# First scales and shifts both from TensorE rows, loads reordered, output scaled in place, first blocks waiting one by one

### What is the reference?

```python
cond_lat = silu(c)[:, None, :]; cond_ctx = silu(c_ctx)[None, None, :]
m_lat = split(cond_lat @ ada_w[i] + ada_b[i], 6, axis=-1)     # shift, scale, gate, ...
m_ctx = split(cond_ctx @ ada_w[i] + ada_b[i], 6, axis=-1)
a_lat = h_lat * (1 + m_lat[1]) + m_lat[0]                     # then @ ret_w_in
a_ctx = h_ctx * (1 + m_ctx[1]) + m_ctx[0]
...
return x * rsqrt(mean(x * x, -1) + eps) * g_final             # rms_norm_2
```

### Which lines change?

- All eight shift blocks join the eight scales in the row weights: eight parts instead of six. Parts 0 and 1 share one semaphore, and part 0 waits for both. Part 7 reuses bank 4. The four "ada" blocks leave the front of SyncE's plan.
- The latents are loaded first on SyncE's queue. The context tokens and the broadcast conditioning are loaded when the scales are made, ahead of the third weight block. The SiLU of the broadcast conditioning moves behind the latents' modulation on ScalarE.
- The final norm scales in place in `h_lat`; nothing waits for a store but the end.
- `first_blocks` waits for each block's split and its bank just before its first matmul, not for all blocks first.

```diff
-ROW_PARTS, ROW_BLOCKS, SHIFT_ROWS = 6, 2, 4
+ROW_PARTS, ROW_BLOCKS = 8, 2
...
     def _build(self):
-        for b in range(SHIFT_ROWS, KD):
-            self._ada(0, b)
...
-            T.wait_ge(s["w_used"], sched.item_of(sched.products[numbers[-1]][1]) + 1)
-            for n in numbers:
-                if sched.former[n] is not None:
-                    by, count = sched.evicted[sched.former[n]]
-                    T.wait_ge(s[f"{by}_evicted"], count)
             for k in range(KD):
                 T.wait_ge(*ready(LAT)(k))
-                for o, slot in places:
+                for n, (o, slot) in zip(numbers, places):
+                    if k == 0:
+                        T.wait_ge(s["w_used"], sched.item_of(sched.products[n][1]) + 1)
+                        if sched.former[n] is not None:
+                            by, count = sched.evicted[sched.former[n]]
+                            T.wait_ge(s[f"{by}_evicted"], count)
...
             for i in range(ROW_PARTS):
-                T.wait_ge(s[f"loaded_row_w{i}"], 16)
+                T.wait_ge(s[f"loaded_row_w{max(i, 1)}"], 16 if i > 1 else 32)
+                if i == ROW_PARTS - 1:
+                    T.wait_ge(s["rows_copied"], 1)
...
             at_once(modulate(LAT))
+            A.wait_ge(s["loaded_cond"], 16)
+            activation(cond[:, :], cond[:, :], ACT.Silu).then_inc(s["silu_cond"], 1)
             bg.append(modulate(CTX))
...
         activation(cond_cols[:, :, :], cond_cols[:, :, :], ACT.Silu).then_inc(s["silu_cond"], 1)
-        A.wait_ge(s["loaded_cond"], 16)
-        activation(cond[:, :], cond[:, :], ACT.Silu).then_inc(s["silu_cond"], 1)
         for i in range(4, ROW_PARTS):
             load_rows(i)
-        nc.scalar.dma_start(h_lat[:, :, :], a["x"]).then_inc(s[f"loaded_x{LAT}"], 16)
-        nc.scalar.dma_start(h_ctx[:, :, :], a["ctx"]).then_inc(s[f"loaded_x{CTX}"], 16)
...
-                if k >= 2 and stored:
-                    V.wait_ge(s[f"stored_out{k % 2}"], 16 * (k // 2))
-                elif k >= 2:
+                if k >= 2 and not stored:
                     V.wait_ge(s["x_lo"], X_BASE[name, LAT] + k - 1)
-                scalar_tensor_tensor(tmp[:, k % 2, 0:NLAT], H[LAT][:, k, :], vc(gain, k), total[LAT],
+                dst = h_lat[:, k, :] if stored else tmp[:, k % 2, 0:NLAT]
+                scalar_tensor_tensor(dst, H[LAT][:, k, :], vc(gain, k), total[LAT],
                                      ALU.mult, ALU.mult).then_inc(s["rms_scaled"], 1)
...
         def retention():
-            for b in range(SHIFT_ROWS, KD):
-                use_item()
+            use_item()
+            use_item()
+            finish_chunk(0, 0, banks[3][:, 2 * KD:4 * KD].rearrange("p (k g) -> p k g", g=2), s["scales"], 1)
             finish_chunk(0, 1, banks[3][:, 0:2 * KD].rearrange("p (k g) -> p k g", g=2), s["scales"], 1)
...
-        nc.sync.dma_start(cond[:, :], a["cond"].partition_broadcast(P)).then_inc(s["loaded_cond"], 16)
+        nc.sync.dma_start(h_lat[:, :, :], a["x"]).then_inc(s[f"loaded_x{LAT}"], 16)
         for i, (kind, *item) in enumerate(sched.plan):
+            if i == 2:
+                S.wait_ge(s["scales"], 1)
+                nc.sync.dma_start(h_ctx[:, :, :], a["ctx"]).then_inc(s[f"loaded_x{CTX}"], 16)
+                nc.sync.dma_start(cond[:, :], a["cond"].partition_broadcast(P)).then_inc(s["loaded_cond"], 16)
...
             S.wait_ge(s["rms_scaled"], RMS_BASE["final"] + k + 1)
-            nc.sync.dma_start(out[:, k, :], tmp[:, k % 2, :]).then_inc(s[f"stored_out{k % 2}"], 16)
-        for i in range(2):
-            S.wait_ge(s[f"stored_out{i}"], 16 * (KD // 2))
+            nc.sync.dma_start(out[:, k, :], h_lat[:, k, :]).then_inc(s["stored_out"], 16)
+        S.wait_ge(s["stored_out"], 16 * KD)
```

More of the change, by code:

```diff
@@ L370, in program @@
     m = Map(nc, PHASE, END)
-    row_w = m.sb("row_w", [P, KD + SHIFT_ROWS, D])
+    row_w = m.sb("row_w", [P, 2 * KD, D])
     rows_of = [tmp[0:2, i // 2, i % 2 * 2 * P:(i % 2 + 1) * 2 * P] for i in range(4)] + [
-        total[LAT][0:2, i * 2 * P:(i + 1) * 2 * P] for i in range(2)]
-    row_bank = (4, 5, 6, 7, 0, 1)
+        total[LAT][0:2, i * 2 * P:(i + 1) * 2 * P] for i in range(2)] + [total[CTX][0:2, :], cond[0:2, 0:2 * P]]
+    row_bank = (4, 5, 6, 7, 0, 1, 2, 4)
     m = Map(nc, PHASE, END)
@@ L809, in first_rows @@
             mm.then_inc(s["scales"], 1)
-            for i in range(4):
-                freed[row_bank[i]] = [(s["rows_copied"], i + 1)]
+            for bank in (4, 5, 6, 7):
+                freed[bank] = [(s["rows_copied"], ROW_PARTS)]
             freed[3] = [(s["modulation"], mod_count(0, 1))]
@@ L1626, in load_rows @@
             blocks = slice(ROW_BLOCKS * i, ROW_BLOCKS * (i + 1))
-            nc.scalar.dma_start(row_w[:, blocks, :], w["ada_rows_0"][blocks].rearrange("b p k -> p b k")).then_inc(s[f"loaded_row_w{i}"], 16)
+            nc.scalar.dma_start(row_w[:, blocks, :], w["ada_rows_0"][blocks].rearrange("b p k -> p b k")).then_inc(s[f"loaded_row_w{max(i, 1)}"], 16)
         nc.scalar.dma_start(cond_cols[:, :, :], a["cond_cols"]).then_inc(s["loaded_cond_cols"], 16)
@@ L1702, in modulation_block @@
             weights["last_dot"] = i + 1
-            if layer == 0 and b == KD - 1:
-                finish_shifts(i)
-            elif b % KD == KD - 1:
+            if b % KD == KD - 1:
                 c = b // KD
                 finish_chunk(layer, c, mod[layer][:, KD * c:KD * c + KD, :], s["w_used"], i + 1)
[L1709 to L1715, removed]
-            use_item()
[L1717 to L1721, removed]
         def finish_chunk(layer, c, src, sem, count):
@@ L2776 @@
            **{f"ada_{l}": np.ascontiguousarray(f["ada_w"][l].T).reshape(6 * KD, P, D) for l in range(2)},
-           "ada_rows_0": np.concatenate([_blocks(f["ada_w"][0][:, D:2 * D]), _blocks(f["ada_w"][0][:, 0:SHIFT_ROWS * P])])}
+           "ada_rows_0": np.concatenate([_blocks(f["ada_w"][0][:, D:2 * D]), _blocks(f["ada_w"][0][:, 0:D])])}
     for n, w2 in enumerate((f["ffn_w2"][0], f["ffn_w2"][1], f["w_down_2"][0])):
```

### Where does the old version spend its time?

How to read it: one execution, slowest core, us unless ns; L and a number is a source line. 1 busy time by engine, 2 the same in 40 slices (tenths; PEclk the granted TensorE clock), 3 DMA queues, 4 the chain that set the end, 5 groups by cost and what they waited for, 6 DMA issues and landing times.

```text
span 3064.8 us, 36911 instructions
## 1 busy us (share of the span) xinstructions
PE 2952.6 (96%) x15064; PEld 2380.5 (78%) x15064; DVE 1486.4 (48%) x2227; ACT 1018.0 (33%) x1667; POOL 287.4 (9%) x379
## 2 busy tenths in 40 slices
PE   7999999999899999999999999998988999999998
PEld 4877788777788888878877778886766688878886
DVE  5657342316755554265555633337555544443333
ACT  3232222213521221255554422224374433332222
POOL 0210010102310000015330200001000000000000
PEclk9999999999999999999999999999999999999999
DMA  6324222111243443112211244322222133323332
GB/s 245 106 66 148 76 65 58 35 31 57 94 136 122 131 124 110 58 47 71 53 52 45 79 128 138 97 89 77 78 69 62 58 87 98 107 86 96 97 97 75
DMA packets 82234, 271.99 MB, mean 89 GB/s; under 512 B 11407, under 2 KB 14777, under 8 KB 81408
## 3 DMA queue, kind: packets, MB, share of 16 engines
q1 hardware_dynamic: 72432, 243.30, 26.2%
q0 software_dynamic: 7280, 16.68, 1.9%
q10 hardware_dynamic: 2352, 9.63, 0.8%
HBM read 267.36 MB, written 8.95 MB: 90 GB/s over the span
## 4 chain that ended last, share of the span: by engine, by line
PE 86%; DVE 6%; ACT 5%; DMA 2%; issue 1%; POOL 0%; DVEq 0%; ACTq 0%
PE bank L645 25%; PE bank L646 24%; PE bank L648 21%; PE bank L650 3%; PE bank L850 3%; PE bank L938 2%; PE bank L928 1%; PE bank L824 1%; PE bank L825 1%; DMA row_w<-in_ada_rows 1%; DVE small L2130 1%; DVE w_lo L1688 1%; PE bank L956 1%; PE bank L675 1%; ACT w_hi L1134 1%
## 5 line engine op out<-in xcount | busy, mean ns | idle before, releaser
L645 PE MATMUL bank<-x_lat_hi,w_hi 128*128 128x512 f32 x2064 | 837.1, 406 | 9.5 <-DVE w_lo L1688 5.7
L646 PE MATMUL bank<-x_lat_lo,w_hi 128*128 128x512 f32 x2064 | 808.4, 392 | 0.0
L1688 DVE TENSOR_TENSOR w_lo<-w_raw,w_hi 128x1024 fp32r<-128x1024 f32 (+3 forms) x410 | 473.3, 1155 | 598.7 <-ACT w_hi L1134 597.8
L648 PE MATMUL bank<-x_lat_hi,w_lo 128*128 128x512 f32 x1802 | 705.6, 392 | 0.0
L1134 ACT ACTIVATE w_hi<-w_raw 128x1024 fp32r<-128x1024 f32 (+3 forms) x410 | 400.7, 978 | 430.7 <-PE bank L650 370.6
L645 PEld LDWEIGHTS bank<-x_lat_hi,w_hi 128*128 128x128 f32 x2064 | 389.7, 189 | 119.2 <-issue 38.4
L646 PEld LDWEIGHTS bank<-x_lat_lo,w_hi 128*128 128x128 f32 x2064 | 390.2, 189 | 76.6 <-issue 4.8
L648 PEld LDWEIGHTS bank<-x_lat_hi,w_lo 128*128 128x128 f32 x1802 | 339.9, 189 | 73.5
L645 PE MATMUL bank<-x_ctx_hi,w_hi 128*128 128x256 f32 x896 | 267.9, 299 | 5.2 <-DVE x_ctx_lo L1760 3.2
L646 PE MATMUL bank<-x_ctx_lo,w_hi 128*128 128x256 f32 x896 | 255.2, 285 | 0.0
L648 PE MATMUL bank<-x_ctx_hi,w_lo 128*128 128x256 f32 x780 | 222.2, 285 | 0.0
(11 more groups left out here) (402 smaller groups left out, 4009.4 us busy)
## 6 DMA issues: line engine op xcount, KB each, us to landing
w_raw<-in_w SPq DMA_DIRECT2D x180, 512.0 KB, 3.6
w_raw<-in_ada SPq DMA_DIRECT2D x84, 512.0 KB, 4.3
w_raw<-in_in SPq DMA_DIRECT2D x62, 512.0 KB, 3.6
w_raw<-in_ret_in SPq DMA_DIRECT2D x48, 512.0 KB, 3.6
w_raw<-in_na_qkv SPq DMA_DIRECT2D x24, 512.0 KB, 3.7
w_raw<-in_w SPq DMA_DIRECT2D x24, 384.0 KB, 3.0
w_raw<-in_ret_out SPq DMA_DIRECT2D x32, 256.0 KB, 2.6
row_w<-in_ada_rows ACTq DMA_DIRECT2D x6, 1024.0 KB, 19.4
```

Of the source, the lines that this page charges most:

```text
L645: matmul(o, hi, x[0][:, k, :], start=k == 0, stop=False)
L646: matmul(o, hi, x[1][:, k, :], start=False, stop=False)
L648: matmul(o, lo, x[0][:, k, :], start=False, stop=False)
L1688: tensor_tensor(w_lo[:, slot, 0:n], w_raw[:, i % NRAW, 0:n], w_hi[:, slot, 0:n].bitcast(F32), ALU.subtract).then_inc(s["w_used"], 1)
```

### What were the times without the change?

| what | before |
|---|---|
| median of 3 executions | 3059.61 us (3057.04 to 3067.41) |
| profiled execution, its time / its span | 3066.08 us / 3064.8 us |
| TensorE matmul busy | 2952.6 us (96%) |
| VectorE busy | 1486.4 us (48%) |
| ScalarE busy | 1018.0 us (33%) |
| mean granted TensorE clock | 0.986 of full speed |
| moved in the first 60 us | 16.93 MB, mean 282 GB/s |

### Faster or slower?

Change in run time: +0.30%.

The changed kernel takes 3071.11 us (median of 10 executions, 3069.68 to 3074.04). The ratio is 1.0030, 95% interval 1.0020 to 1.0039: 6 to 12 us slower. The two profiled executions flatter the change: 3069.76 us (span 3068.2) against 3066.08 (span 3064.8), only 3.7 us apart.

The account below looks back on a forecast made before the run. The prediction took the start to be bound by TensorE working through the row weights. Its terms, +7.1 +1.7 +1.0 -4.4 = +5.4 us on 3059.6, gave 3065 us, range 3057 to 3072.

Parts of the forecast that it names:

- Two more row parts: Kernel start, TensorE's row products: two parts added to the chain at 3.5 us a part, +7.1 us.
- The later start: First row products: part 0 waits for part 1, at 14.5 us, 2.9 us later, less 1.2 us standstill: +1.7 us.
- The SiLU of the conditioning: Opening, ScalarE: it now stands before the context modulation, estimated +1 us at the first context product.
- The end: Final norm: eight scalings without waits and one last store take 7.9 us instead of 12.3, -4.4 us.
- The waits one by one in `first_blocks`: Stage starts: they act where the last modulated tile or a split ends last; counted as 0.
- the prediction's rival: Parts 0 and 1 land by 11.6 us, SiLU hidden, about 1 us gained at six stage starts: 3055 us; no own chance.

### Why the direction was right and the size too small

**The main cause.** The changed kernel is 0.30% slower (0.20 to 0.39%; 3071.1 against 3063.2 us) because the first product of the first weight block comes 10.7 us later, and what follows it in the opening stage adds 1.6 us, while the end gives back only 4.7. Of the 10.7 us, 5.1 are a later start of the row products and 5.5 their longer run, 29.4 us for eight parts against 24.0 for six. The row products of the first scales and shifts run on TensorE, nothing else can start before they are done, and the change made this one chain longer and started it later. With the two extra parts loaded but not multiplied, the first product came at 45.2 us, not 51.6, and the kernel took 3066.8 us, a ratio of 1.0007 to the kernel before.

**Two more row parts would cost 7.1 us: right.** Each part but the first takes 3.45 us on TensorE in these traces, so two take 6.9. With two fewer multiplied the row products took 6.1 us less, since the first part happened to be slower by 0.8 there. The four blocks that VectorE gave up had run beside TensorE's work: VectorE's busy time fell by 9 us, and the kernel gained nothing by it.

**The later start would cost 2.9 us, less 1.2 us of waits that go: the step that failed.** The start moved by 5.1 us, to 16.8 us, 2.2 more than forecast. The waits between parts, 1.3 us, did go. The prediction let part 0 wait for part 1 and took part 1 to be there at 14.5 us, earlier than the 15.8 us it had read for it in the kernel before, for another mix of loads, which no row priced. It landed at 16.6; before the change it had landed at 15.2. Now 3 MB (the latents and two weight blocks) are issued on the other queue in the first two microseconds, where 1 MB of conditioning and, by 2.2 us, three blocks of 0.5 MB stood; 4.7 MB had been moved when part 0 landed, 3.7 before (334 GB/s over 14.0 us, 320 over 11.6). Of the 5.1 us, 2.7 are the shared semaphore: with a wait of part 0's own TensorE started at 14.0 us, though the median fell by 0.4 us only (3070.7 us). The other 2.4 are the loads: with the latents behind the rows as well, it started at 8.5 us and the first product came at 43.8. A transfer on one queue takes bandwidth from the other: 418 to 420 GB/s were moved from 8.5 to 14 us in either kernel, however it was shared out. The Trainium skill, page "DMA: Bandwidth & Descriptors", section "Issuing engines are not separate DMA queues", says that transfers started by different engines run on the same 16 DMA engines and interleave. The runs agree: part 0 took 7.2 us to land with the latents behind the rows, 12.7 with them on the other queue.

**The SiLU of the conditioning, now behind the first product on ScalarE, would cost 1.0 us: too low.** The 1.0 stood there without a row. It cost about 1.7: the last eviction of the first queries came 12.4 us later, the first product 10.7. Moved behind that eviction, the SiLU of 1.9 us was paid at the next weight split instead. ScalarE's idle time lies elsewhere in this stage (2.5 us just before that eviction), and no run put the SiLU there. Before the change it ran while TensorE waited for the first row part.

**The end, with the output scaled in place and no wait for stores, would gain 4.4 us: right.** It gained 4.7 in the trace, and this edit alone made the kernel before faster, a ratio of 0.9987 (0.9977 to 0.9996).

**The waits one by one in `first_blocks` were counted as 0: nearly right.** With the joint waits put back TensorE's waits at the five later stage starts were longer by 0.6 us in all, not by the 1 us each of the prediction's rival.

**The sum.** Forecast: +7.1 + 1.7 + 1.0 - 4.4 = +5.4 us. By the traces: the row products end 10.6 us later, the rest of the opening stage adds 1.7, the end gives 4.7: +7.6. The medians differ by 7.9, with an interval of 6 to 12, so that the two agree so closely is partly luck. The miss is 1.8 us at the row products' end (the later start was put 2.2 us too low, the longer run 0.4 too high) and 0.7 us of the SiLU, less 0.3 at the end. The forecast gave 76% to a change within 0.3%; the measured 0.30% lies on that border. Besides, the level was taken from three executions with a median of 3059.6 us, where 25 have 3063.7; the absolute forecast of 3065 us missed by 4 us for that alone. The two profiled spans, 3.4 us apart, would show a smaller loss than forecast; the long stretch between the opening and the end took 4.2 us less in the changed kernel's trace, with 47.8 us at the lower clock level against 61.4.

### What carries over to other kernels?

When work is moved off an engine, ask first whether it was on the path: four blocks taken from a VectorE with time to spare cost 7 us on the TensorE chain that everything waits for. At a kernel's start, put ahead on every queue only what is needed first, and give the first piece a wait of its own; loads on another queue delay it just as well. The small change at the end, taken by itself, would have been the faster kernel here (3060.4 us against 3071.1).

### What did the runs show of the hardware?

The first row part always took longer than the others, 5.0 to 6.1 us against 3.45. Busy time in stretches of the changed kernel (stretch, length, busy us and records of TensorE, its weight loads, VectorE, ScalarE and GpSimd, then granted clock, DMA share and GB/s):

```profile
16.80:20.00 3.20, 3.20 (x8) 0.96 (x9) 0.00 (x0) 0.00 (x0) 0.00 (x0) 1.00 1.02 410
20.00:22.00 2.00, 2.00 (x10) 0.77 (x9) 0.00 (x0) 0.00 (x0) 0.00 (x0) 1.00 1.07 402
22.00:46.00 24.00, 24.00 (x113) 9.35 (x110) 1.23 (x1) 3.56 (x8) 0.00 (x0) 1.00 0.40 158
...
51.60:57.00 5.40, 5.40 (x13) 4.24 (x14) 5.25 (x10) 2.64 (x5) 0.00 (x0) 0.50 1.00 407
```
